# Gathering the expert rows of a PEER layer: u and v side by side in one table, one 8 KB row per pick, twelve slots, batches of four

## The diff under test

The host concatenates u and v along the columns, so that one row of 8 KB holds u and v of one expert. One gather of 1 MB fetches both for 128 partitions. There are twelve slots of 8 KB: eight over the whole of ab, four over c2, where the weights of query(0) and query(1) lay (hence the wait for qp_ps 2). The loops of DVE, ACT and PE run in batches of four picks: four dot products, one Gelu over four, the weights of four, two rows for DVE and two for PE. A slot is filled again when its v half is used.

top_pairs(1) runs directly after top_pairs(0), ahead of the first dot product. top_pairs(2) runs in the middle of group 0 and top_pairs(3) in the middle of group 1, with the matching gate_exp on ACT; query(2) and similarities(2) come ahead of group 0, query(3) and similarities(3) at the start of group 1. The last four picks are fetched apart: four rows of u, then four rows of v, as rows of 4 KB with indices 2e and 2e + 1 (last_indices), the last row of v in two halves. There are 60 gathers of 1 MB, 7 of 512 KB and 2 of 256 KB.

```diff
+BATCH = 4
+BATCHES = TOPK // BATCH
+AB_SLOTS, SLOTS = 8, 12
+PREFETCHED = 2
...
+    uv_more = c2[:].rearrange("p s d -> p (s d)").bitcast(F32).rearrange("p (s d) -> p s d", d=D)
...
+    def slot(n):
+
+        at = n % SLOTS
+        return ab[:, 2 * at:2 * at + 2] if at < AB_SLOTS else uv_more[:, 2 * (at - AB_SLOTS):2 * (at - AB_SLOTS) + 2]
...
         top_pairs(0)
+        top_pairs(1)
         dve.wait_ge(h_done, 2)
         for i in range(HG):
-            dots(i)
-            weights(i)
-            if i + 1 < HG:
-                top_pairs(i + 1)
...
-            add_rows(i)
+            for b in range(BATCHES):
+                if b == BATCHES // 2 and i + 2 < HG:
+                    top_pairs(i + 2)
+                    if i + 2 == HG - 1:
+                        last_indices()
+                dots(i, b)
+                weights(i, b)
+                add_rows(i, b)
...
+        pool.wait_ge(first_pick, 1)
+        for n in range(PICKS - BATCH):
+            i, k = n // TOPK, n % TOPK
+            if k == (i == 0) or k == 8:
+                pool.wait_ge(top_done, 2 * i + k // 8 + 1)
+            if n == AB_SLOTS:
+                pool.wait_ge(qp_ps, 2)
+            if n >= SLOTS:
+                pool.wait_ge(*used((n - SLOTS) // TOPK, (n - SLOTS) % TOPK))
+            pool.indirect_dma_start(
+                out=slot(n).rearrange("p a d -> p (a d)"), out_offset=None, in_=uv,
+                in_offset=bass.IndirectOffsetOnAxis(
+                    ap=first_expert if n == 0 else expert[:, i, k:k + 1], axis=0)).then_inc(row_in[n % SLOTS], 16)
+        pool.wait_ge(last_ready, 1)
+        rows_of_4k, rows_of_2k = (uv.rearrange("n (a d) -> (n a) d", a=a) for a in (2, 4))
+        for part, at in enumerate((last_u, last_v)):
+            for k in range(BATCH):
+                n = PICKS - BATCH + k
+                if part == 0:
+                    pool.wait_ge(*used((n - SLOTS) // TOPK, (n - SLOTS) % TOPK))
...
+                pool.indirect_dma_start(
+                    out=slot(n)[:, part], out_offset=None, in_=rows_of_4k,
+                    in_offset=bass.IndirectOffsetOnAxis(ap=at[:, k:k + 1], axis=0)).then_inc(
+                        last_v_in[k] if part else row_in[n % SLOTS], 16)
...
+        query(PREFETCHED)
+        similarities(PREFETCHED)
         for i in range(HG):
-            if 1 <= i < HG - 1:
-
-                query(i + 1)
-                similarities(i + 1)
+            if 1 <= i < HG - PREFETCHED:
+
+                query(i + PREFETCHED)
+                similarities(i + PREFETCHED)
...
-        "u": u,
-        "v": v,
+        "uv": np.concatenate([u, v], axis=1),
```

More of the change, by code:

```diff
@@ L536, in gate_exp, with weights @@
                                  accum_out=gate_sum[:, i:i + 1]).then_inc(exp_done, 1)
[L538 to L542, removed]
+        def weights(i, b):
+            four = slice(BATCH * b, BATCH * (b + 1))
+            act.wait_ge(dot_done, TOPK * i + BATCH * (b + 1))
+            nc.scalar.activation(gelu[:, i, four], dot[:, i, four], ACTF.Gelu).then_inc(gelu_done, 1)
+            act.wait_ge(weight_done, BATCHES * i + b + 1)
+            for k in (k for k in range(BATCH * b, BATCH * (b + 1)) if not by_dve(i, k)):
                 n = used(i, k)[1] - 1
@@ L860, in dots, with weights @@
                 dve.drain().then_inc(dot_done, 1)
[L862 to L868, removed]
+        def weights(i, b):
+            four = slice(BATCH * b, BATCH * (b + 1))
+            if b == 0:
+                dve.wait_ge(exp_done, i + 1)
+                nc.vector.reciprocal(gate_rec[:, i:i + 1], gate_sum[:, i:i + 1])
+                dve.drain()
+            dve.wait_ge(gelu_done, BATCHES * i + b + 1)
+            nc.vector.scalar_tensor_tensor(out=weight[:, i, four], in0=gelu[:, i, four], scalar=gate_rec[:, i:i + 1],
+                                           in1=score[:, i, four], op0=ALU.mult, op1=ALU.mult)
@@ L869, in weights, with add_rows @@
             dve.drain().then_inc(weight_done, 1)
-        def add_rows(i):
-            for k in (k for k in range(TOPK) if by_dve(i, k)):
-                dve.wait_ge(row_in[k], 16 * (2 * i + 2))
+        def add_rows(i, b):
+            for k in (k for k in range(BATCH * b, BATCH * (b + 1)) if by_dve(i, k)):
+                n = TOPK * i + k
+                dve.wait_ge(*v_in_slot(n))
                 if i == 0 and k == 1:
-                    nc.vector.tensor_scalar(acc, ab[:, k], weight[:, i, k:k + 1], None, ALU.mult)
+                    nc.vector.tensor_scalar(acc, slot(n)[:, 1], weight[:, i, k:k + 1], None, ALU.mult)
@@ L876, in add_rows, with last_indices @@
                 else:
-                    nc.vector.scalar_tensor_tensor(out=acc, in0=ab[:, k], scalar=weight[:, i, k:k + 1], in1=acc,
+                    nc.vector.scalar_tensor_tensor(out=acc, in0=slot(n)[:, 1], scalar=weight[:, i, k:k + 1], in1=acc,
                                                    op0=ALU.mult, op1=ALU.add)
                 dve.drain().then_inc(v_dve, 1)
+        def last_indices():
+            dve.drain()
+            mine = expert[:, HG - 1, TOPK - BATCH:]
+            nc.vector.tensor_scalar(last_u, mine, 1, 0, ALU.logical_shift_left, ALU.bitwise_or)
+            nc.vector.tensor_scalar(last_v, mine, 1, 1, ALU.logical_shift_left, ALU.bitwise_or)
+            for half in range(2):
+                nc.vector.tensor_scalar(last_halves[:, half:half + 1], expert[:, HG - 1, TOPK - 1:TOPK], 2, 2 + half,
+                                        ALU.logical_shift_left, ALU.bitwise_or)
+            dve.drain().then_inc(last_ready, 1)
@@ L960, in _ @@
         pool.wait_ge(lo_done, turn(U_OUT - 1) + 1)
[L961 to L966, removed]
-                        pool.indirect_dma_start(
[L968 to L988, removed]
@@ new lines, in _ @@
+        pool.wait_ge(last_ready, 1)
[5 more added lines that the diff above has]
+                    pool.wait_ge(*used((n - SLOTS) // TOPK, (n - SLOTS) % TOPK))
+                if part == 1 and k == BATCH - 1:
+                    for half, cols in enumerate(LN2_PIECES):
+                        pool.indirect_dma_start(
+                            out=slot(n)[:, 1, cols], out_offset=None, in_=rows_of_2k,
+                            in_offset=bass.IndirectOffsetOnAxis(
+                                ap=last_halves[:, half:half + 1], axis=0)).then_inc(last_in[half], 16)
+                    continue
+                pool.indirect_dma_start(
+                    out=slot(n)[:, part], out_offset=None, in_=rows_of_4k,
+                    in_offset=bass.IndirectOffsetOnAxis(ap=at[:, k:k + 1], axis=0)).then_inc(
+                        last_v_in[k] if part else row_in[n % SLOTS], 16)
@@ L1288, in add_row @@
                     pe.wait_ge(last_in[half], 16)
-                done = mm(bank[FFN_BANK][rows(half)], diag[:, (n - 1) % DIAGS], ab[:, k, cols],
+                done = mm(bank[FFN_BANK][rows(half)], diag[:, (at - 1) % DIAGS], slot(n)[:, 1, cols],
                           start=False, stop=(i, k) == LAST)
```

50 lines of the change are left out of this document (26 added, 24 removed).

## The program it belongs to

```
q = (h @ wq).reshape(n, 8, 2, 128)                      # 8 heads, 2 sides
s1, s2 = q[:, :, 0] @ subkeys[0].T, q[:, :, 1] @ subkeys[1].T
v1, i1 = top_k(s1, 16);  v2, i2 = top_k(s2, 16)
sc, ci = top_k(all sums v1 + v2, 16)                    # eid: the 16 experts, of 16384
gate = softmax(sc)
act = gelu(sum_d h[d] * u[eid, d])                      # a dot product with a row of u
out = sum over heads and picks of (gate * act) * v[eid] # a weighted sum of rows of v
```

## Where the time went without the edit

| | |
|---|---|
| median of 3 runs | 332.77 us (330.21 to 334.25) |
| the profiled execution | 329.9 us, of which 327.7 are the span of core 1, the slowest |
| spans of the 8 cores | 322.9 to 327.7 us |
| PE, DVE, ACT, POOL busy | 178.8, 204.2, 70.9, 159.5 us |
| bytes moved by DMA, core 1 | 96.51 MB, 294 GB/s over the span |

### Profiler output for the unedited kernel

The page is one execution under the profiler, slowest core; times in us unless marked ns, Lnnn a source line. Parts: engine busy times, 40 slices in busy tenths (PEclk is TensorE's granted clock), DMA queues, the critical chain, the costliest instruction groups (busy, mean ns, idle before and its releaser), DMA issues.

```text
span 327.7 us, 3228 instructions; the slowest of 8 cores (322.9 to 327.7 us)
## 1 busy us (share of the span) xinstructions
PE 178.8 (55%) x977; PEld 81.0 (25%) x977; DVE 204.2 (62%) x458; ACT 70.9 (22%) x159; POOL 159.5 (49%) x158
## 2 busy tenths in 40 slices
PE   5999999989896700355710054770036540004981
PEld 1344764875354400010310010140000100001220
DVE  2554369942138867717888653988872698884433
ACT  4525278552024002400020040020040100004000
POOL 0000040260006788852888882588886088888500
PEclk9999999999999655575765555575555565555686
DMA  7999999999934999999999999799999979999941
GB/s 209 314 327 280 318 346 307 345 325 333 319 122 144 305 307 325 318 335 305 296 326 318 323 336 326 274 276 331 329 329 332 327 236 309 305 320 333 375 172 32
DMA packets 27634, 96.51 MB, mean 294 GB/s; under 512 B 3127, under 2 KB 3895, under 8 KB 27618
## 3 DMA queue, kind: packets, MB, share of 16 engines
q0 software_dynamic: 18448, 67.12, 62.8%
q1 hardware_dynamic: 8610, 28.12, 26.7%
q10 hardware_dynamic: 560, 1.07, 1.3%
HBM read 95.74 MB, written 0.28 MB: 293 GB/s over the span
## 4 chain that ended last, share of the span: by engine, by line
POOL 29%; DMA 22%; issue 17%; PE 16%; DVE 9%; POOLq 2%; DVEq 2%; SPq 2%; ACT 1%
POOL ab L986 28%; DMA ab<-in_v,picks 8%; DMA ab<-in_u,picks 7%; DMA pack_bt<-in_pack_b 5%; PE bank L996 2%; PE bank L998 2%; PE bank L997 2%; PE bank L1202 2%; DMA ab<-in_xT 2%; SPq L330 2%; PE bank L1289 1%; POOLq L939 1%; PE bank L1247 1%; PE bank L1124 1%; DVE c L877 1%
## 5 line engine op out<-in xcount | busy, mean ns | idle before, releaser
L1289 PE MATMUL bank<-ab,c 128*64 128x512 f32 x132 | 57.6, 983 | 128.0 <-issue 76.4
L986 POOL DMA_INDIRECT ab<-in_u,picks x63 | 75.0, 1191 | 43.2 <-DVEq L879 26.6
L858 DVE CUSTOM_DVE_ANT_0 c<-ab,cmp_in 128x1024 f32<-128x1024 f32 x64 | 78.4, 1225 | 19.0 <-issue 12.1
L986 POOL DMA_INDIRECT ab<-in_v,picks x63 | 69.9, 1110 | 17.0 <-issue 17.0
L1289 PEld LDWEIGHTS bank<-ab,c 128*64 128x64 f32 x132 | 10.8, 196 | 168.5 <-issue 134.9
L877 DVE SCALAR_TENSOR_TENSOR c<-ab,picks,c 128x1024 f32<-128x1024 f32 x30 | 38.5, 1284 | 14.7 <-DMA ab<-in_v,picks 12.1
L923 POOL TENSOR_SCALAR cmp_in<-pack_at 128x16 f16<-128x16 f32 x4 | 1.9, 468 | 45.1 <-DMA cmp_in<-cmp_stage 44.9
L540 ACT ACTIVATE picks<-picks 128x16 f32<-128x16 f32 x4 | 0.9, 217 | 83.8 <-DVEq L860 63.8
L1247 PE MATMUL bank<-c,kT 128*64 128x256 f32 x128 | 16.7, 419 | 0.0
L967 POOL DMA_INDIRECT ab<-in_u,picks x1 | 1.2, 1164 | 27.7 <-DVE picks L800 27.7
L996 PE MATMUL bank<-ab,c 128*128 128x512 f16 x32 | 13.2, 414 | 2.5 <-DVE ab L578 2.5
(11 more groups left out here) (194 smaller groups left out, 303.1 us busy)
## 6 DMA issues: line engine op xcount, KB each, us to landing
c<-in_units SPq DMA_DIRECT2D x32, 512.0 KB, 17.7
ab<-in_units SPq DMA_DIRECT2D x14, 512.0 KB, 13.5
ab<-in_xT SPq DMA_DIRECT2D x4, 512.0 KB, 8.3
ab<-in_v,picks POOLq DMA_INDIRECT x65, 10.6
bias<-bias_line ACTq DMA_DIRECT2D x2, 512.0 KB, 15.1
ab<-in_u,picks POOLq DMA_INDIRECT x64
pack_bt<-in_pack_b SPq DMA_DIRECT2D x1, 594.0 KB, 16.1
own<-in_xown SPq DMA_DIRECT2D x1, 320.0 KB, 12.7
```

Source lines behind the costliest of these rows:

```text
L858: nc.vector.tensor_tensor_reduce(out=junk, in0=ab[:, k], in1=h, scale=1.0, scalar=0.0, op0=ALU.mult, op1=ALU.add, accum_out=dot[:, i, k:k ...
L986: pool.indirect_dma_start(out=ab[:, k], out_offset=None, in_=(u, v)[table], in_offset=bass.IndirectOffsetOnAxis(ap=expert[:, i, k:k + 1], ...
L1289: done = mm(bank[FFN_BANK][rows(half)], diag[:, (n - 1) % DIAGS], ab[:, k, cols], start=False, stop=(i, k) == LAST)
```

## Forecast, written ahead of the run

The gather stage was taken as bound by a core's part of shared memory, not POOL. 329.9 - 6.3 + 1 + 2.8 = 327.4, times 1.0087 gave 330.2 us; range 317 to 341, likeliest case 324 to 336.

## On the chip

The edit saved 2.9% of the run time.

| | before | changed |
|---|---|---|
| median, us | 332.94 (330.21 to 334.25, 4 runs) | 323.42 (321.50 to 327.55, 4 runs) |
| ratio, 95% interval | 1 | 0.9705 (0.9611 to 0.9800) |
| profiled execution, us | 329.9 | 321.5 |
| slowest core | 1, span 327.7 | 2, span 319.4 |

Two more measurements on other chips gave 0.9808 (0.9758 to 0.9859) and 0.9795 (0.9750 to 0.9840). The change makes the kernel 2 to 3% faster. I had forecast 0.8%. Some executions of any kernel are a few per cent slower, with the cores of one die at a lower clock; medians and ranges hold them, the ratios leave them out.

What follows compares the result with a forecast made beforehand.

Steps and rivals of the forecast that it cites:

- Bound by what a core gets of the memory, not by POOL: Gather stage: a core's part of a shared memory sets the pace, two neighbours summing to 641 GB/s; gather issue does not.
- Bytes, -6.3 us: Gather stage: same bytes in 8 KB rows move 3% faster than the 209.1 us at 321 GB/s, -6.3 us.
- the 15.5%: Gather stage: most the 8 KB row could gain, 32 us, if 0.060 us per packet is a real cost.
- The rival at 320.8 us: Gather stage: the longer row is really faster, 7.5% or 15.7 us; 320.8 us in all, chance 0.33.
- the row is cut in two: Gather packets: by the skill's preference for at most 4096 bytes, the 8 KB row splits and gains 0 instead of -6.3.
- Issue, 0 us: POOL's gathers: even at double issue time, 2.4 us against 3.27 us of transfer, POOL stays ahead; 0 us.
- Batches, 9.4 us each, hidden: DVE in the gather stage: four picks take 9.4 us against 13.1 us of transfers, so they are hidden.
- Slots, +1 us: Twelve slots at the third and fourth expert search: late return leaves DMA dry, between -2.3 and +6.3 us, taken as +1.
- S1 + S2: Lengths of the second and third expert searches on DVE together; DMA runs dry if they exceed 30.7 us.
- core 1's stalls twice: Third and fourth searches: two searches of 18.3 us each leave DMA dry 9.5 us in all, +6.3 us.
- Tail, +2.8 us: End of the kernel: DVE and PE finish 1.3 to 4.4 us later behind the last landing; middle taken, +2.8 us.
- The slower rival: Third and fourth searches: slots come back too late, with no pace gain and a long tail; 343.6 us, chance 0.20.

Runs made afterwards that it cites:

- the cut rows: Changed kernel with each 8 KB row gathered as two 4 KB rows, from two tables (348.88 us) or from the one joined table (347.32 us).
- the first series: Follow-up runs measured beside the changed kernel again (321.42 us) and the kernel before (328.82 us); the other such group had the kernel before at 329.43 us.

## Review

### Why the prediction was right or wrong

*Bound by what a core gets of the memory, not by POOL.* Right about POOL: its busy time in the stage fell from 133 to 149 us to some 75, and its waits are for slots. Not right about the memory alone. The argument was that the two neighbours sum to 641 GB/s, as if they divided a fixed amount; the same two sum to 653 with the cut rows (327 and 326) and to 673 with the longer row (336 and 337). So 641 was no fixed amount, and the pace does depend on the row length.

*Bytes, -6.3 us: the term that was too small.* It measured -9.4 us. The direction was right and the share was not: "I take a fifth of it" should have been a little under a third of the 15.5%. The upper bound itself stood on a bad row. Queue 10 gave the line a constant of 0.060 us per packet. With both kernels queue 0 gives its own line: 0.178 us for 3638 bytes before, and 0.621 x 319.4 x 16 / 9808 = 0.324 us for 6842 now. Its slope is 0.0453 us per KB (1,000 bytes) and its constant 0.014 us. By this estimate an 8 KB packet takes 0.385 us and two of 4 KB 0.398: 3.4% less, which agrees with the cut rows (322 to 327 against 335 to 338). The remaining difference to 321 is the pace of core 6 that I had chosen: before, the cores other than 1 and 3 moved 320 to 328 from 105 to 295. The rival at 320.8 us came nearer to the 323.4 than the forecast did, but its 7.5% did not happen.

The sentence from DMA: Bandwidth & Descriptors, "SWDGE vs HWDGE vs iDMA", in the Trainium skill, read as "the row is cut in two", does not hold here: half as many packets, and the larger ones were 3 to 4% better. The 358 GB/s that the Trainium skill, HBM Reference, "Specifications (TRN2)", states for a core when both of a domain stream were approached (337) and not reached.

*Issue, 0 us.* Right: POOL waits, it is not waited for.

*Batches, 9.4 us each, hidden.* Right: from the dot product at 131.40 to the end of the two additions at 140.44 (137.75 + 2.69), 9.0 us, and VectorE waits for gathers.

*Slots, +1 us: wrong in sign, by 3.9 us.* The next slot was to be issued at 137.6 + S1 + S2. The formula came out (159.7 by it on core 2, 159.46 in the trace), though partly by luck: the second search began at 110.3 and not 108.2, and what followed was shorter by as much. S1 + S2 = 22.1 left 8.6 us to spare. What failed is "core 1's stalls twice": I carried the 18.3 us search of before over to the change. The stage has no dry place, and core 1's old lateness of 2.9 us went away, near the lower end (-2.3) that I had named. The stalls shrink as well: with 4 KB rows, the same slots and the same order they were up to 7.22 us long, on the cores of one die, and made a search of 29 us; with 8 KB rows the longest single ones of VectorE in the searches were 3.7 us. Before, core 1 had up to 4.4. What causes them is not shown. It is not the two tables, but the halved number of gathers and of queued rows remains a candidate beside the row length.

*Tail, +2.8 us: place and size right, the parts not.* It measured +2.9 (2.8 to 5.7 us behind the last byte). VectorE needed 12.3 us from row 59 to its last addition, against 13.1, and was done 0.1 us behind the last byte, the lower end of 0.1 to 3.2. PE was put at 3.5 us behind VectorE's additions and was in fact at 5.6: the summed row and two rows came behind them, in part at the low clock, which I had not costed. One part too long and one too short made the right sum; that is luck. The run in which PE takes the last rows shows that most of this tail can be had back.

*The sum.* The pace (-9.4), core 1's lateness (-2.9), the later start (+1.7), the end of the stream (-0.6) and the tail (+2.9) make -8.3 us, where I had -2.5 (-6.3, +1 and +2.8). So 3.1 us of the miss are the term of the bytes, 3.9 the slots, and the start and the end of the stream, which I had not costed, give 1.1 back. The forecast was 2% too slow. The wide range of 317 to 341 held the result, but the likeliest case's own 324 to 336 did not, by half a microsecond. A time below 326.1 us had 0.35, less than the 0.46 for no clear change.

*The slower rival* (343.6 us) is real as a mechanism and did not occur: it needs searches longer than 30.7 us together. The stalled cores of the runs with 4 KB rows met it, one search earlier than I had placed it.

### What to carry to other kernels

Where gathers keep the DMA full, join rows that are always fetched together. Here twice the row length gave 3 to 4% of pace, and the same slots and batches with short rows were 8% slower in all. Take the price of a packet from the queue in question, not from a line through another queue. A joined row needs its slots: with four fewer, all of the gain was lost and more. And with a faster stream, look at what stands behind the last byte: taking the last additions from VectorE to PE, with the summed row earlier and no warm-up, gave 4.1 us on top of the 7.0 that the change had brought in the same series.

### What I had not expected of the hardware

Instructions of PE and VectorE can start microseconds apart although they wait for nothing that the trace shows: 2.3 us between PE's multiplications and 7.22 us once on VectorE. A full DMA alone does not do it, since the DMA share stays at 0.99 long after the stalls end in the changed kernel. They were on the cores of one die only in each profile, 4 to 7 in the first series and 0 to 3 in the second, never on both. POOL, which issues the gathers, kept its 1.21 us per gather throughout.

They go with the number of gathers that POOL issues one behind the other at the start. The sum of VectorE's pauses over 0.6 us without a visible wait, up to 140 us, over the cores of the die that has them:

| gathers in a row, row length | POOL issues until, us | pauses, us |
|---|---|---|
| 8 of 8 KB (eight slots) | 111 | 0 on all cores |
| 12 of 8 KB (changed kernel) | 114 to 117 | 1.6 to 4.6 |
| 16 of 4 KB (eight slots) | 121 | 6.4 to 10.9 |
| 24 of 4 KB (twelve slots, one or two tables) | 129 to 131 | 14.9 to 21.8 |

Issuing, queued rows and row length change together in these rows, and the last two differ in chip as well, so this names a suspect and not a cause. Six slots with two gathers a pick (12 gathers of 4 KB rows) beside the changed kernel (12 of 8 KB) would part the row length from the count; it was not run.

An 8 KB row goes through POOL's gather queue as one packet, and rows of 16 KB on a hardware queue moved 340 to 351 GB/s where rows of 4 KB moved 319 to 331.

Three refinements stay untried: the last batch worked off as two of two, that together with the longer rows of the query weights, and a batch with two dot products more, which would have measured VectorE's spare time.
